# Rotary of layer 1: the swap of the 32-row halves moved from a permutation product to four DMAs per group

**Profiler page.** How to read it: one execution, slowest core, us unless ns; L and a number is a source line. 1 busy time by engine, 2 the same in 40 slices (tenths; PEclk the granted TensorE clock), 3 DMA queues, 4 the chain that set the end, 5 groups by cost and what they waited for, 6 DMA issues and landing times.

```text
span 602.9 us, 10417 instructions; the slowest of 8 cores (598.7 to 602.9 us)
## 1 busy us (share of the span) xinstructions
PE 578.7 (96%) x3959; PEld 525.2 (87%) x3959; DVE 443.4 (74%) x822; ACT 358.6 (59%) x669; POOL 93.9 (16%) x95
## 2 busy tenths in 40 slices
PE   2999999999999999999999999999999999999996
PEld 1999988887888889999999999898779999999663
DVE  4853698857544599888888676788749999998563
ACT  3567456345423487666666355657648777776553
POOL 0040000694002340000000022234404100000000
PEclk9999999999999999999999999999989999999999
DMA  7993238434422079998776566764407789993471
GB/s 216 327 325 127 71 98 247 144 105 153 154 72 71 17 215 291 225 305 254 208 221 211 143 212 207 238 212 143 140 1 216 230 261 323 334 329 122 142 242 39
DMA packets 31929, 114.47 MB, mean 190 GB/s; under 512 B 3600, under 2 KB 4072, under 8 KB 31880
## 3 DMA queue, kind: packets, MB, share of 16 engines
q1 hardware_dynamic: 31432, 112.37, 61.1%
q10 hardware_dynamic: 448, 1.45, 0.7%
HBM read 111.70 MB, written 2.34 MB: 189 GB/s over the span
## 4 chain that ended last, share of the span: by engine, by line
PE 79%; DVE 9%; issue 4%; DMA 3%; POOL 2%; ACT 2%; SPq 0%; POOLq 0%; DVEq 0%; ACTq 0%
PE psum L917 31%; PE psum L918 14%; PE psum L863 7%; PE psum L864 7%; PE psum L865 7%; DVE ring_lo L1349 4%; PE psum L1142 2%; DMA raw<-in_weights 2%; PE psum L1144 2%; PE psum L1143 2%; PE psum L1151 2%; DMA raw<-in_xm 1%; POOL rope_a L828 1%; POOL probs_b L375 1%; POOL q_t L834 1%
## 5 line engine op out<-in xcount | busy, mean ns | idle before, releaser
L917 PE MATMUL psum<-xa,ring_hi 128*128 128x448 f32 (+1 forms) x864 | 245.8, 360 | 2.9 <-DVE xa L1354 1.3
L918 PE MATMUL psum<-xa,ring_lo 128*128 128x224 f32 (+1 forms) x864 | 214.8, 249 | 0.0
L917 PEld LDWEIGHTS psum<-xa,ring_hi 128*128 128x128 f32 x864 | 162.2, 188 | 10.8 <-DVE xa L1354 2.2
L918 PEld LDWEIGHTS psum<-xa,ring_lo 128*128 128x128 f32 x864 | 165.3, 191 | 0.0
L1349 DVE TENSOR_TENSOR ring_lo<-raw,ring_hi 128x1024 fp32r<-128x1024 f32 x108 | 133.0, 1238 | 28.7 <-ACT ring_hi L455 28.7
L455 ACT ACTIVATE ring_hi<-raw 128x1024 fp32r<-128x1024 f32 x108 | 112.7, 1051 | 39.0 <-PE psum L865 20.1
L1349 DVE TENSOR_TENSOR ring_lo<-raw_late,ring_hi 128x1024 fp32r<-128x1024 f32 x68 | 83.0, 1229 | 6.7 <-ACT ring_hi L455 6.5
L455 ACT ACTIVATE ring_hi<-raw_late 128x1024 fp32r<-128x1024 f32 x68 | 71.3, 1056 | 8.1 <-PE psum L1144 3.3
L917 PE MATMUL psum<-hid_hl,ring_hi 128*128 128x448 f32 x176 | 55.6, 374 | 0.0
L918 PE MATMUL psum<-hid_hl,ring_lo 128*128 128x224 f32 x176 | 46.6, 265 | 0.0
L863 PE MATMUL psum<-wk_hi,ring_hi 128*128 128x264 f32 x112 | 33.8, 301 | 12.0 <-DVE wk_lo L1381 11.4
(11 more groups left out here) (348 smaller groups left out, 1072.1 us busy)
## 6 DMA issues: line engine op xcount, KB each, us to landing
raw<-in_weights SPq DMA_DIRECT2D x100, 512.0 KB, 5.2
raw_late<-in_weights SPq DMA_DIRECT2D x68, 512.0 KB, 5.4
raw_last<-in_weights SPq DMA_DIRECT2D x12, 512.0 KB, 8.4
x_stats<-in_x_rows SPq DMA_DIRECT2D x7, 512.0 KB, 14.3
raw<-in_xm SPq DMA_DIRECT2D x7, 512.0 KB, 5.3
raw_early<-in_weights SPq DMA_DIRECT2D x4, 512.0 KB, 14.8
raw<-in_xt SPq DMA_DIRECT2D x4, 512.0 KB, 10.6
raw_early<-in_xt SPq DMA_DIRECT2D x2, 512.0 KB, 12.1
```

The lines of the kernel that those rows point to most:

```text
L917: pe.matmul(out[:, 0:2 * n], hi, x[:, k, :, c0:N0], start=first, stop=False)
L918: return pe.matmul(out[:, 0:n], lo, x[:, k, 0, c0:N0], start=False, stop=last)
```

**Old kernel.**

| | before |
|---|---|
| time, median of 3 runs | 603.93 us (603.81 to 604.65) |
| the profiled execution | 604.69 us, span of its slowest core 602.9 us |
| TensorE busy | 578.7 us, 96% |
| VectorE, ScalarE, GpSimd busy | 443.4, 358.6, 93.9 us |
| query stage, 407 to 431 us: TensorE, VectorE, ScalarE busy | 22.69, 18.95, 17.67 of 24.00 us |
| same stretch: granted clock, DMA share | 1.00, 0.46 |
| key stage, 397 to 403 us: TensorE, VectorE busy, DMA share | 5.60, 5.93 of 6.00 us, 0.87 |
| swap products (L1213) | 20 matmul records of 0.29 to 0.35 us, two for each of the 10 groups |

**Task.**

```python
def rope(x, pos):
    half = x.shape[-1] // 2
    inv = ROPE_THETA ** (-jnp.arange(half, dtype=jnp.float32) / half)
    ang = pos.astype(jnp.float32)[:, None] * inv[None, :]
    cos = jnp.cos(ang)[:, None, :]
    sin = jnp.sin(ang)[:, None, :]
    x1, x2 = xf[..., :half], xf[..., half:]
    return jnp.concatenate([x1 * cos - x2 * sin, x2 * cos + x1 * sin], axis=-1)
```

**Modification.** The swap product and its permutation matrix are gone. After `rope_sum` the queue of the weight loads issues four copies from SBUF to SBUF, 32 partitions each, into a new tile `rope_swapped` (two buffers, in memory that is free then). The loads of weights are cut at those points so that none that waits for a later slot stands in front of a swap. VectorE's sine product and ScalarE's next write of `rope_t` wait for 64 on the semaphore of the buffer (4 DMAs of 16).

```diff
+            def swap_halves(n, w):
+                sp.wait_ge(rope_sum, n + 1)
+                for r in range(0, P, 32):
+                    to = r + 32 if r % 64 == 0 else r - 32
+                    sp.dma_start(rs[to:to + 32, n % 2, 0:w], rt[r:r + 32, n % 2, 0:w]).then_inc(swap_ld[n % 2], 16)
...
-            stream(STREAM_OF[AT["dn0", 0]], STREAM_OF[AT["gu1", 8]])
+            sent = loads_after(AT["kk", 1] + AHEAD)
+            stream(STREAM_OF[AT["dn0", 0]], sent)
+            for j in range(N_KK):
+                swap_halves(j, N0)
+            for i in range(N_Q1):
+                upto = loads_after(AT["q1", i] + AHEAD - 1)
+                stream(sent, upto)
+                sent = upto
+                swap_halves(N_KK + i, N1)
+            stream(sent, STREAM_OF[AT["gu1", 8]])
...
                 if n >= 2:
                     act.wait_ge(rope_cos, n - 1)
-                    act.wait_ge(swapped, n - 1)
+                    act.wait_ge(swap_ld[n % 2], 64 * (n // 2))
...
-            def swap_halves(n, bank, at_col, w):
-                pe.wait_ge(rope_sum, n + 1)
-                pe.matmul(psum[:, bank, at_col:at_col + w], field("swap"), rt[:, n % 2, 0:w], start=True, stop=True).then_inc(swapped, 1)
...
-                dve.wait_ge(swapped, n + 1)
+                dve.wait_ge(swap_ld[n % 2], 64 * (n // 2 + 1))
                 if n >= 2:
                     dve.wait_ge(rpe, n - 1)
-                dve.tensor_tensor(rb[:, n % 2, 0:w], psum[:, bank, at_col:at_col + w], sinr[:, c0:N0], ALU.mult).then_inc(ev, 1)
+                dve.tensor_tensor(rb[:, n % 2, 0:w], rs[:, n % 2, 0:w], sinr[:, c0:N0], ALU.mult).then_inc(ev, 1)
```

More of the change, by code:

```diff
@@ L150 @@
 FIELDS = [("gains", (7, KD)), ("wg", (KD, 2 * HA)), ("bias", (2 * HA,)), ("valid", (NTILE,)), ("neg", (NTILE,)),
-          ("ident", (P,)), ("mask_a", (2, N0)), ("swap", (P,)), ("cos", (N0,)), ("sin", (N0,)), ("sel", (HA, P)),
+          ("ident", (P,)), ("mask_a", (2, N0)), ("cos", (N0,)), ("sin", (N0,)), ("sel", (HA, P)),
           ("sinks", (QH,)), ("sinks_s", (KVH,)), ("m_in", (1,))]
@@ L269, in _build @@
                                         ("h_rms", [P, KD, N1], F32))
+    (rs,), e_rs = region(stage0 + N_O1 * D * 4, ("rope_swapped", [P, 2, N0], F32))
+    assert e_rs <= f1
     hidh, hidl = hidx[:, :, 0, :], hidx[:, :, 1, :]
@@ L309, in _build @@
     ev, dnd, silu, hid, hid_hi, hid_lo = (sem(x) for x in ("ev", "dn_done", "silu", "hid", "hid_hi", "hid_lo"))
-    tabs, rope_sum, swapped, rope_cos, rpe = sem("rope_tables"), sem("rope_sum"), sem("rope_swapped"), sem("rope_cos"), sem("rope_e")
+    tabs, rope_sum, rope_cos, rpe = sem("rope_tables"), sem("rope_sum"), sem("rope_cos"), sem("rope_e")
+    swap_ld = [sem("rope_swapped0"), sem("rope_swapped1")]
     half_d, tgd, qd, od, ktc, kl_done = (sem(x) for x in ("half_d", "tg_d", "q_d", "o_d", "kt_copied", "k_local_d"))
@@ L418, in _, with loads_after @@
             sp.dma_start(vc[0:CKEYS, :], a["v_cache"]).then_inc(cache_ld, 16)
-            stream(STREAM_OF[AT["dn0", 0]], STREAM_OF[AT["gu1", 8]])
+            def swap_halves(n, w):
[3 more added lines that the diff above has]
+                    sp.dma_start(rs[to:to + 32, n % 2, 0:w], rt[r:r + 32, n % 2, 0:w]).then_inc(swap_ld[n % 2], 16)
+            def loads_after(p):
+                return min(i for i in range(STREAM_OF[AT["dn0", 0]], len(STREAM)) if RAW_PREV[i] is not None and RAW_PREV[i] > STREAM_OF[p])
+            sent = loads_after(AT["kk", 1] + AHEAD)
[8 more added lines that the diff above has]
+            stream(sent, STREAM_OF[AT["gu1", 8]])
             sp.wait_ge(ev, G_Q1)
@@ L1208, in _ @@
                 m.then_inc(used, 1)
-            def swap_halves(n, bank, at_col, w):
-                pe.wait_ge(rope_sum, n + 1)
-                pe.matmul(psum[:, bank, at_col:at_col + w], field("swap"), rt[:, n % 2, 0:w], start=True, stop=True).then_inc(swapped, 1)
-            for j in range(N_KK):
-                swap_halves(j, 5 + j, 0, N0)
             def scores(n):
@@ L1300, in _ @@
                     group(G_Q1 + i, AT["q1", i], xa, 4 if i == 0 else None, OWN0)
-                if 0 <= i - 1 < N_Q1:
-                    swap_halves(N_KK + i - 1, (G_Q1 + i - 1) % 4, 2 * N1, N1)
                 if i == N_Q1:
@@ L1735, in rope_halves, with rope_sine @@
                 second_half(rt[:, n % 2, 0:N0 - c0], first_of_ffn(0) + N_GU + KD + n + 1, g % 4, c0, rope_sum)
-            def rope_sine(n, bank, at_col, c0):
+            def rope_sine(n, c0):
                 w = N0 - c0
-                dve.wait_ge(swapped, n + 1)
+                dve.wait_ge(swap_ld[n % 2], 64 * (n // 2 + 1))
                 if n >= 2:
                     dve.wait_ge(rpe, n - 1)
-                dve.tensor_tensor(rb[:, n % 2, 0:w], psum[:, bank, at_col:at_col + w], sinr[:, c0:N0], ALU.mult).then_inc(ev, 1)
+                dve.tensor_tensor(rb[:, n % 2, 0:w], rs[:, n % 2, 0:w], sinr[:, c0:N0], ALU.mult).then_inc(ev, 1)
             for j in range(N_KK):
@@ L1752, in _ @@
             for j in range(N_KK):
-                rope_sine(j, 5 + j, 0, 0)
+                rope_sine(j, 0)
             dve.wait_ge(used, AT["vv", 1] + 1)
@@ L1816, in _ @@
                 if 0 <= i - 1 < N_Q1:
-                    rope_sine(N_KK + i - 1, (G_Q1 + i - 1) % 4, 2 * N1, OWN0)
+                    rope_sine(N_KK + i - 1, OWN0)
                 if at_step(i - 4):
@@ L1929, in core_constants @@
     cos, sin = rotary_tables(pos)
-    half = np.arange(P) // 32 * 32
-    swap = np.eye(P, dtype=np.float32)[half // 32 * 32 + np.arange(P) % 32 + np.where(half % 64 == 0, 32, -32)]
     sel = np.zeros((P, HA, P), np.float32)
@@ L1934, in core_constants @@
     sel.reshape(P, -1)[MASK_ROW:MASK_ROW + OWN // CHUNK, 0:P + KEYS] = np.concatenate([row_chunk, mask_rows], axis=1)
-    return {"ident": np.eye(P, dtype=np.float32), "valid": valid, "neg": neg, "mask_a": mask_a, "swap": swap, "cos": cos,
+    return {"ident": np.eye(P, dtype=np.float32), "valid": valid, "neg": neg, "mask_a": mask_a, "cos": cos,
             "sin": sin, "sel": sel}
```

**Forecast.** The prediction took TensorE to bound the kernel in the query stage (busy 22.69 of 24.00 us). It summed 603.9 - 1.6 (swap products) + 0.5 (keys 0.3, drain 0.2) = 602.8 us, 80% between 601.6 and 607.5 us.

**After the run.** The kernel now needs 1.8% more time.

| | before | after |
|---|---|---|
| time, median | 604.29 us (603.81 to 604.98, 4 runs) | 615.19 us (613.97 to 616.88, 4 runs) |
| ratio to before | | 1.0176, 95% interval 1.0153 to 1.0199 |
| profiled execution, span of its slowest core | 604.69, 602.9 us | 616.88, 615.1 us |
| spans of the 8 cores | 598.7 to 602.9 us | 607.8 to 615.1 us |
| mean granted clock of the cores, over the whole span | 0.995 to 0.999 | 0.976 to 0.993 |

The change costs 10.9 us; I had forecast a gain of 1.1 us.

What follows compares the result with a forecast made beforehand.

Steps and rivals of the forecast that it cites:

- The product costs about 0.2 us per query group, all on the path, 1.6 us.: Query stage, TensorE: each swap product costs about 0.2 us between matmuls; dropping it in eight query groups saves 1.6 us.
- The swap lands 3.5 to 4.3 us after the sum.: Query groups: the small copies, behind a 512 KB load landing 4.2 us after issue, land 3.5 to 4.3 us after the sum.
- 3.8 us may pass without being felt.: Query groups: sum ends at 426.10 us, sine product starts at 429.91 us, so four copies may take 3.8 us unfelt.
- VectorE absorbs half a microsecond per step.: Query steps: VectorE idles about 0.8 us per step and absorbs the half microsecond missing at worst.
- The keys may miss by about 0.3 us.: Key groups: VectorE wants the first sum's swap 5 us later; eight copies behind a load may just miss, about 0.3 us.
- The drain may lose 0.2 us.: Drain after the last query group, where everything is latency: may lose another 0.2 us.
- The strongest way to the other side: Query groups: copies take 6 us, VectorE stalls, 6 us more, keys one more, 611 us; slower by over 0.2%: 0.28.
- The chance of 0.28 given to a slower kernel: Whole kernel: 0.28 for slower by over 0.2%, beside 0.43 for faster by over 0.2% and 0.29 for within 0.2%.

**Why the prediction was wrong.**

The change made the kernel 10.9 us slower (604.3 to 615.2 us); 602.8 us had been forecast. **The main cause is the time from a query group's sum to the landing of its last copy, and in it the four issues, one behind the other.** With the queries alone swapped by four copies the kernel was 1.28% (7.7 us) slower than before; with one copy per query group in place of four, which moves the same bytes but leaves the rows in their order, 0.30% (1.8 us). On cores at the full clock throughout, the query stage took 44.2 us with the product, 44.9 us with one copy and 49.8 us with four (and 10 unused products in a stall). The rest is the keys, which by copies alone cost 0.72% (4.3 us), and the low clock that follows the stalls. The issues are not all of it: with keys and queries both by one copy the kernel was still 1.28% slower, against 1.76% with four, and the intervals overlap.

- *The product costs about 0.2 us per query group, all on the path, 1.6 us.* Mis-sized, nearly to nothing. Without it, and with one copy per group, the last three sums stood 3.8 to 4.1 us apart on all cores, against 3.9 us with the product. TensorE had no idle time from 417 to 430 us before; without the product it was idle for 0.6 us there (on the core that kept its clock), waiting for the softmax results that GpSimd writes. So 0.2 us less on one engine did not shorten the step.
- *The swap lands 3.5 to 4.3 us after the sum.* This is the first of two terms that failed. It counted the flight and not the issue. Four copies of 18 KB took 2.36 us to issue, 0.59 us each, more than the 0.33 us of a 512 KB load, and the last then needed 1.8 to 4.1 us. In the changed kernel the first query group's last copy landed 4.4 to 5.2 us after its sum, over the 8 cores. For the second group it was 5.3 to 6.5 us, since the queue was issuing a load when the sum came, or still the first group's copies.
- *3.8 us may pass without being felt.* This is the second term that failed, and by more: it is true of the later steps alone. The first query groups have no attention work between them, and their sine products followed their sums by 1.9 and 2.3 us. VectorE waited about 2 us for the copies in each of these two steps, and TensorE stood still for 2.0 to 2.9 us ahead of the first scores, so every later step began behind. One row from the middle of a pipeline had been taken for all of it.
- *VectorE absorbs half a microsecond per step.* It had far more to absorb: its waits for copies came to 10.2 us on the slowest core, 7.7 us of it in the query steps. It runs in order, so splits, maxima and sums behind the sine product waited with it.
- *The keys may miss by about 0.3 us.* They missed by 2.4 us: the first query group started 4.1 us after the last value product instead of 1.66 us. The load just ahead was seen, but not that the copies behind it would land 4.8 us (median) after issue, on top of two rounds of issues. With the keys alone by copies the kernel was 0.72% (4.3 us) slower; one copy in place of four only brought the 4.1 us to 3.2 us. What is left is more than the issues; that it is the loads ahead in the queue is my reading and was not tested by itself.
- *The drain may lose 0.2 us.* From the last group's sum to the output projection it took 17.5 us (median) before and after: nothing lost. With the queries alone by copies it took 18.5 us.
- *The clock.* The prediction gave it no term, as if it stayed at 1.00. In or behind most of its stalls, of 2.0 to 4.3 us, TensorE went to the lower level, 1.2 GHz (granted clock 0.50 from 421 to 427 us on the slowest core; 1.00 before), and its pairs of matmuls took 0.46 us instead of 0.24 us. In the profiled execution of the changed kernel the core with a granted clock of 0.93 in the query stage needed 49.5 us for it, the one with 0.79 needed 55.1 us, so up to 5.6 us on the worst core go with the clock, on top of the waits. That is a comparison between cores; no run changed the clock alone. Filling a stall with unused products did not pay: with 10 of them ahead of the first scores, and the keys by product, the clock there stayed at 1.00 for 6 us longer and the time stayed the same (1.28% both), because TensorE then stood still again, 1.7 us for a softmax step of ScalarE, while VectorE was busy 5.83 of 6 us. With 16 at the keys it was 1.43% against 1.76%, with intervals that overlap.
- *The strongest way to the other side* named the right mechanism, copies that land too late for VectorE, which works in order, with 6 us and 611 us. The time was 4 us worse than that; it had neither the short first steps nor the clock, and one microsecond for the keys. The chance of 0.28 given to a slower kernel was too small.

Two places in the Trainium skill, page "DMA: Bandwidth & Descriptors". Section "Issuing engines are not separate DMA queues" says that the sequencer's time to start a DMA "is usually small relative to the DMA itself". For one copy here it was a fifth, 0.59 us of 2.9 us to landing (median); for four in a row it was not small, 2.36 us of issues in one swap. The section "Anatomy of one DMA — SWDGE (gpsimd) path" puts the fixed cost of one DMA issued from GpSimd at about 2.0 us. These copies were issued from SyncE; their shortest landing was 1.7 us, of the same size, and no run here shows the other path.

**What to carry to other kernels.**

Before a product is traded for a copy, add up issue, queue and flight from the instruction that makes the data to the one that needs it, and hold that against the shortest gap in the pipeline, which here was in its first steps, not in its steady ones. Small copies cut by rows multiply the issue time: with four of 18 KB per query group (keys by product) this kernel took 5.9 us longer than with one of 72 KB, for the same bytes. Look at the clock core by core: a wait at the start of a stage can cost again behind it. That an engine is 96% busy does not mean that what is taken off it comes off the time.

**What was not expected of the hardware.**

A copy of 32 partitions from SBUF to SBUF held the issuing queue longer (0.59 us) than a load of 128 partitions and 512 KB from HBM (0.33 us); a copy of 128 partitions by 144 columns held it for 0.47 us. The last of four copies of 18 KB landed 1.8 to 4.1 us after its issue, with the same size each time, so something other than size sets that time; what it is was not tested. The clock did not follow the length of the stall alone: with queries by one copy it fell after a stall of 1.4 us on one core and did not fall after one of 2.0 us on another.
